# A moving operand in two parts for two up-projections, and another sharing of a depthwise convolution's taps

## The diff under test

Activations of the up-projections lie side by side as `x_two[:, kt, 0]` (hi) and `x_two[:, kt, 1]` (lo). The new `multiply_two` multiplies `w_hi` with both in one matmul of 512 columns and `w_lo` with hi in one of 256. The products with lo come out in a half of their own (the cross half), so a chunk takes four PSUM banks, `sums` and `small` in turn; ScalarE copies the cross half to SBUF and VectorE adds the main half. In the FFN ScalarE scales the newest tap from that sum, where it read PSUM before; in the MLP the ReLU moves into VectorE's squaring. Down-projections use the same banks through `down_sums`. In the convolution ScalarE and GpSimd take 13 taps and VectorE 18; in the last chunk TensorE takes 11, VectorE 12 and GpSimd 8. VectorE joins partial sums 512 columns at a time.

```diff
-POOL_TAPS = 11
-PE_TAPS_LAST = 19
+POOL_TAPS = 13
+POOL_TAPS_LAST = 8
+PE_TAPS_LAST = 11
...
-            x_whole = sb("x_whole", [P, KT, T], scope=s)
-        x_hi = sb("x_hi", [P, KT, T], F32R)
-        x_lo = sb("x_lo", [P, KT, T], F32R)
+            x_whole = sb("x_whole", [P, KT, 2, T], scope=s)
+        x_two = sb("x_two", [P, KT, 2, T], F32R)
+        x_hi, x_lo = x_two[:, :, 0, :], x_two[:, :, 1, :]
...
+        def four(bank):
+
+            if bank == 0:
+                return sums[:, :, :, :].rearrange("p a b n -> p (a b) n")
+            return small[:, :, :]
+
+        def down_sums(i, m):
+            return four(i)[:, 2 * m:2 * m + 2, :]
+
+        def multiply_two(pe, s, bank, before=None):
+
+            pe.wait_ge(bank_read[s.pair], s.reads())
+            to = four(bank)
+            for k in range(s.size):
+                if before is not None:
+                    before(k * UK, (k + 1) * UK)
+                pe.wait_ge(lo_ready, s.rounds(k + 1))
+                for t in range(UK):
+                    kt = k * UK + t
+                    both = x_two[:, kt, :, :].rearrange("p a t -> p (a t)")
+                    for b in range(CH // P):
+                        c = slice(t * CH + b * P, t * CH + (b + 1) * P)
+                        pe.matmul(to[:, b, :], w_hi[:, s.slot(k), c], both, start=kt == 0, stop=False,
+                                  skip_group_check=True)
+                        mm = pe.matmul(to[:, b, 0:T], w_lo[:, s.slot(k), c], x_two[:, kt, 0, :], start=False,
+                                       stop=kt == KT - 1, skip_group_check=True)
+                mm.then_inc(unit_used, 1)
+
+        def cross_half(bank):
+            return four(bank)[:, :, T:]
+
+        def main_half(bank):
+            return four(bank)[:, :, 0:T]
...
-            for n in range(POOL_TAPS):
+            for n in range(pool_taps(c)):
...
         def taps_join(dve, c):
...
-            for b in range(CV_B):
-                o = cv[:, CV_B * c + b, :]
-                dve.tensor_tensor(o, small[:, 2 + c % 2, b * T:(b + 1) * T], o, ALU.add).then_inc(cv_added, 1)
...
+            o = cv[:, CV_B * c:CV_B * (c + 1), :]
+            dve.tensor_tensor(o, dve_sums(c).rearrange("p (b t) -> p b t", t=T), o, ALU.add).then_inc(cv_added, CV_B)
...
+        def taps_join_last(dve, own):
+
             dve.wait_ge(cv_tap, TAPS_ONE * LAST + CV_B * DVE_TAPS_LAST)
+            dve.wait_ge(cv_pooled, POOL_TAPS * LAST + POOL_TAPS_LAST)
+            o = cv[:, CV_B * LAST:, :]
+            own.step(dve.tensor_tensor(o, dve_sums(LAST).rearrange("p (b t) -> p b t", t=T), o, ALU.add))
+            own.wait()
             dve.wait_ge(cv_diag_used, CV_B * PE_TAPS_LAST)
...
+            pe_sums = small[:, 2 + LAST % 2, :].rearrange("p (b t) -> p b t", t=T)
+            dve.tensor_tensor(o, pe_sums, o, ALU.add).then_inc(cv_added, CV_B)
...
-            def last_tap(s, to, f, i, m):
-
+            def newest_tap(s, to, f, i, m):
+
+                act.activation(pad2[:, :, FF_TAPS - 1:], cross_half(m), ACT.Copy).then_inc(ff_cross, 1)
+                act.wait_ge(bank_read[s.pair], s.reads(1))
                 for b in range(4):
                     w = parm_at("ffn_conv", at(2 * FF // P * (FF_TAPS - 1) + FF // P * m + b, (f, KT), (i, 4)))
-                    act.activation(to[:, b, :], chunk_sums(s)[:, b, :], ACT.Copy, scale=w)
+                    ins = act.activation(to[:, b, :], pad2[:, b, FF_TAPS - 1:], ACT.Copy, scale=w)
+                ins.then_inc(ff_newest, 1)
...
-                    last_tap(s, ff_g, f, i, 0)
-                    act.activation(pad2[:, :, FF_TAPS - 1:], chunk_sums(s), ACT.Copy).then_inc(bank_read[s.pair], 1)
+                    newest_tap(s, ff_g, f, i, 0)
...
             square_act(act, CV_C - 3)
-            diag_act(act, RING, CV_B * PE_TAPS_LAST)
+            products_act(act, LAST, 0, POOL_TAPS_LAST)
...
-                        act.activation(ml_r[:, :, :], chunk_sums(s), ACT.Relu).then_inc(bank_read[s.pair], 1)
+                        act.activation(ml_r[:, :, :], cross_half(m), ACT.Copy).then_inc(ml_cross, 1)
...
             def up_taps(s, to, f, i, m):
 
+                dve.wait_ge(ff_cross, at(m + 1, (f, 8), (i, 2)))
+                dve.tensor_tensor(pad2[:, :, FF_TAPS - 1:], main_half(m), pad2[:, :, FF_TAPS - 1:],
+                                  ALU.add).then_inc(bank_read[s.pair], 1)
                 dve.wait_ge(bank_read[s.pair], s.reads(1))
+                dve.wait_ge(ff_newest, at(m + 1, (f, 8), (i, 2)))
...
+                        dve.wait_ge(ml_cross, at(m + 1, (L[0], 4), (i, 2)))
+                        dve.tensor_tensor(ml_r[:, :, :], main_half(m), ml_r[:, :, :], ALU.add).then_inc(bank_read[s.pair], 1)
                         dve.wait_ge(bank_read[s.pair], s.reads(1))
-                        own.step(dve.tensor_tensor(ml_r[:, :, :], ml_r[:, :, :], ml_r[:, :, :], ALU.mult))
+                        own.step(dve.scalar_tensor_tensor(out=ml_r[:, :, :], in0=ml_r[:, :, :], scalar=0.0,
+                                                          in1=ml_r[:, :, :], op0=ALU.max, op1=ALU.mult))
```

More of the change, by code:

```diff
@@ L478, in build_program @@
         silu_done = sem("silu_done")
+        ff_cross = sem("ff_cross")
+        ff_newest = sem("ff_newest")
         ff_split = sem("ff_split")
@@ L520, in build_program @@
         cv_split = sem("cv_split")
+        ml_cross = sem("ml_cross")
         ml_split = sem("ml_split")
@@ L589, in ahead, with multiply @@
             return SLOTS, s.size + (0 if last else SLOTS)
-        def multiply(pe, s, a_hi, a_lo, turned, width=CH, k0=0, before=None, beside=None):
+        def multiply(pe, s, a_hi, a_lo, turned, width=CH, k0=0, before=None, beside=None, to=None):
             if s.chunk >= 2:
@@ L615, in multiply @@
                             first = kt == 0 and b % 2 == 0
-                            steps = [(wh, x_whole[:, kt, :])] if whole else [(wh, ah), (wh, al), (wl, ah)]
+                            steps = [(wh, x_whole[:, kt, 0, :])] if whole else [(wh, ah), (wh, al), (wl, ah)]
                         else:
-                            o = sums[:, s.pair, b, 0:width]
+                            o = sums[:, s.pair, b, 0:width] if to is None else to[:, b, 0:width]
                             ah, al = a_hi[:, k0 + kt, b * P:(b + 1) * P], a_lo[:, k0 + kt, b * P:(b + 1) * P]
@@ L803, in nf_hi_act @@
                     for kt in (2 * g, 2 * g + 1):
-                        to = x_whole[:, kt, :] if u == NF_CONV and g in CV_WHOLE else x_hi[:, kt, :]
+                        to = x_whole[:, kt, 0, :] if u == NF_CONV and g in CV_WHOLE else x_hi[:, kt, :]
                         ins = act.activation(to, nf_x[:, kt, :], ACT.Identity, bias=shift(kt))
@@ L1189, in build_program @@
         mod_spare = sums[:, spot("cross_out", 2).pair, 0, 0:MOD_B]
+        mod_ffn = sums[:, 1, 0, 0:MOD_B]
         def mod_sum(pe, used, to=small[:, 3, 0:MOD_B]):
@@ L1593, in build_program, with pool_taps @@
         LAST = CV_C - 1
-        DVE_TAPS_LAST = TAPS - PE_TAPS_LAST
         DVE_TAPS = TAPS - POOL_TAPS
+        DVE_TAPS_LAST = TAPS - PE_TAPS_LAST - POOL_TAPS_LAST
         TAPS_ONE = CV_B * DVE_TAPS
+        def pool_taps(c):
+            return POOL_TAPS_LAST if c == LAST else POOL_TAPS
         def diag_act(act, first, last):
@@ L1637, in products_act @@
                 for b in range(CV_B):
-                    j = DVE_TAPS + n
+                    j = TAPS - pool_taps(c) + n
                     u, w = pad30[:, c % 2, b, j:j + T], parm("dw", KT * j + CV_B * c + b)
@@ L1660, in pooled, with dve_sums @@
                 ins.then_inc(cv_pooled, 1)
+        def dve_sums(c):
+            return small[:, 2 + min(c, LAST - 1) % 2, :]
         def tap_dve(dve, c, n):
@@ L1665, in tap_dve @@
             u, w = pad30[:, c % 2, b, j:j + T], parm("dw", KT * j + CV_B * c + b)
-            o = cv[:, CV_B * c + b, :] if c == LAST else small[:, 2 + c % 2, b * T:(b + 1) * T]
+            o = dve_sums(c)[:, b * T:(b + 1) * T]
             if n == 0:
                 dve.wait_ge(glu_done, CV_B * (c + 1))
-                if c == LAST:
-                    dve.wait_ge(cv_begun, c - 1)
             if j:
                 dve.wait_ge(cv_tap, TAPS_ONE * c + n - CV_B + 1)
-            if j == 0 and c != LAST:
+            if j == 0:
                 ins = dve.tensor_scalar(o, u, w, None, ALU.mult)
@@ L1682, in taps_join @@
             dve.wait_ge(cv_pooled, POOL_TAPS * (c + 1))
-            for b in range(CV_B):
-                o = cv[:, CV_B * c + b, :]
-                dve.tensor_tensor(o, small[:, 2 + c % 2, b * T:(b + 1) * T], o, ALU.add).then_inc(cv_added, 1)
-        def taps_add(dve):
+            o = cv[:, CV_B * c:CV_B * (c + 1), :]
+            dve.tensor_tensor(o, dve_sums(c).rearrange("p (b t) -> p b t", t=T), o, ALU.add).then_inc(cv_added, CV_B)
+        def taps_join_last(dve, own):
             dve.wait_ge(cv_tap, TAPS_ONE * LAST + CV_B * DVE_TAPS_LAST)
```

(61 more changed lines are left out.)

## What the kernel has to compute

```python
def conv_ffn(hn, w_up, ffn_conv, w_down):
    up = causal_dwconv(hn @ w_up, ffn_conv)          # 3 taps
    gate, val = jnp.split(up, 2, axis=-1)
    return (jax.nn.silu(gate) * val) @ w_down

def _conv_mixer(h, w_in, b_in, dw_w, dw_b, ln_g, ln_b, w_out, b_out):
    u = h @ w_in + b_in
    a, gt = jnp.split(u, 2, axis=-1)
    u = a * jax.nn.sigmoid(gt)
    u = lax.conv_general_dilated(u, dw_w[:, None, :], window_strides=(1,),
        padding=[(CONV_WIDTH - 1, 0)], dimension_numbers=('NWC', 'WIO', 'NWC'),
        feature_group_count=D_MODEL) + dw_b
    u = jax.nn.silu(_layer_norm(u, ln_g, ln_b))
    return u @ w_out + b_out

# in second_block, after the mixer
u = jnp.square(jax.nn.relu(h @ mlp_w1[i]))
x = x + (1.0 + g2[:, None, :]) * (u @ mlp_w2[i])
```

## The kernel as it stood

| | busy us | share of the span | instructions |
|---|---|---|---|
| TensorE | 2648.0 | 97% | 18312 |
| VectorE | 1835.2 | 67% | 2016 |
| ScalarE | 1275.7 | 47% | 1629 |
| GpSimd | 201.9 | 7% | 249 |

### One profiled run, no edit

The page is one execution under the profiler, slowest core; times in us unless marked ns, Lnnn a source line. Parts: engine busy times, 40 slices in busy tenths (PEclk is TensorE's granted clock), DMA queues, the critical chain, the costliest instruction groups (busy, mean ns, idle before and its releaser), DMA issues.

```text
span 2740.3 us, 47131 instructions
## 1 busy us (share of the span) xinstructions
PE 2648.0 (97%) x18312; PEld 2466.9 (90%) x18312; DVE 1835.2 (67%) x2016; ACT 1275.7 (47%) x1629; POOL 201.9 (7%) x249
## 2 busy tenths in 40 slices
PE   7999999999999998999999989997989999999998
PEld 6999998999998887998899879896889898898997
DVE  5675647778778877776577656997665555555554
ACT  6544426533344445554344455665454334343342
POOL 1000000000000000000000002652000000000000
PEclk9999999999999999999999999998999999999999
DMA  5633435888989875776677644442555666666654
GB/s 185 177 116 101 131 96 194 304 288 307 328 305 328 286 257 191 263 240 222 191 260 241 222 139 154 148 153 70 184 155 185 193 184 189 190 181 192 188 184 153
DMA packets 269376, 553.15 MB, mean 202 GB/s; under 512 B 17025, under 2 KB 54962, under 8 KB 267954
## 3 DMA queue, kind: packets, MB, share of 16 engines
q1 hardware_dynamic: 249698, 442.06, 50.4%
q0 software_dynamic: 18720, 102.77, 11.2%
q10 hardware_dynamic: 816, 6.29, 0.6%
HBM read 548.96 MB, written 2.10 MB: 201 GB/s over the span
## 4 chain that ended last, share of the span: by engine, by line
PE 79%; DVE 8%; DMA 6%; ACT 3%; issue 2%; SPq 1%; POOLq 0%; DVEq 0%; ACTq 0%
PE sums L623 71%; DMA mod_raw<-in_mod_w_dram 3%; PE small L1493 3%; DVE w_lo L579 3%; DVE small L1676 2%; DVE mod_acc L1183 1%; ACT w_hi L570 1%; DMA raw<-in_conv_w_in_dram 1%; DMA raw<-in_w_br_dn_dram 1%; PE small L1616 1%; PE small L1195 1%; SPq L637 1%; DMA raw<-in_w_in_dram 1%; PE sums L1229 0%; DMA raw<-in_w_br_sb_dram 0%
## 5 line engine op out<-in xcount | busy, mean ns | idle before, releaser
L579 DVE TENSOR_TENSOR w_lo<-raw,w_hi 128x1024 fp32r<-128x1024 f32 x822 | 1012.5, 1240 | 742.1 <-ACT w_hi L570 739.2
L570 ACT ACTIVATE w_hi<-raw 128x1024 fp32r<-128x1024 f32 x822 | 868.3, 1059 | 1287.3 <-PE sums L623 1154.9
L623 PE MATMUL sums<-x_hi,w_hi 128*128 128x256 f32 x3984 | 1142.2, 287 | 13.8 <-DVE w_lo L579 8.3
L623 PE MATMUL sums<-x_lo,w_hi 128*128 128x256 f32 x3984 | 1131.3, 284 | 0.0
L623 PE MATMUL sums<-x_hi,w_lo 128*128 128x256 f32 x3984 | 1130.9, 284 | 0.0
L623 PEld LDWEIGHTS sums<-x_hi,w_hi 128*128 128x128 f32 x3984 | 768.6, 193 | 22.8 <-DVE w_lo L579 12.3
L623 PEld LDWEIGHTS sums<-x_lo,w_hi 128*128 128x128 f32 x3984 | 769.0, 193 | 1.4 <-issue 1.0
L623 PEld LDWEIGHTS sums<-x_hi,w_lo 128*128 128x128 f32 x3984 | 768.6, 193 | 0.0
L623 PE MATMUL sums<-w_hi,y_hi 128*128 128x512 f32 x928 | 364.9, 393 | 6.6 <-issue 6.4
L623 PE MATMUL sums<-w_hi,y_lo 128*128 128x512 f32 x928 | 363.4, 392 | 0.0
L623 PE MATMUL sums<-w_lo,y_hi 128*128 128x512 f32 x928 | 363.3, 392 | 0.0
(11 more groups left out here) (358 smaller groups left out, 2103.9 us busy)
## 6 DMA issues: line engine op xcount, KB each, us to landing
raw<-in_mlp_w_dram SPq DMA_DIRECT2D x256, 512.0 KB, 4.2
raw<-in_w_in_dram SPq DMA_DIRECT2D x198, 512.0 KB, 4.5
mod_raw<-in_mod_w_dram POOLq DMA_DIRECT2D x128, 768.0 KB, 6.4
raw<-in_w_up_dram SPq DMA_DIRECT2D x128, 512.0 KB, 4.3
raw<-in_w_down_dram SPq DMA_DIRECT2D x64, 512.0 KB, 4.5
raw<-in_conv_w_in_dram SPq DMA_DIRECT2D x128, 256.0 KB, 3.8
raw<-in_w_o_dram SPq DMA_DIRECT2D x32, 512.0 KB, 5.8
raw<-in_conv_w_out_dram SPq DMA_DIRECT2D x32, 512.0 KB, 4.0
```

The costliest lines, as they stand in the source:

```text
L570: act.activation(w_hi[:, s.slot(k), :], raw[:, s.slot(k), :], ACT.Copy).then_inc(hi_ready, 1)
L579: dve.tensor_tensor(w_lo[:, s.slot(k), :], raw[:, s.slot(k), :], w_hi[:, s.slot(k), :].bitcast(F32), ALU.subtract).then_inc(lo_ready, 1)
L623: mm = pe.matmul(o, l, r, start=first and i == 0, stop=end and i + 1 == len(steps), skip_group_check=True)
```

## Expected

TensorE was taken to bound the kernel. Output blocks 27, FFN loss -2, convolution 8 and last chunk 3 sum to 36 us gained, so 2706 us, 8 times in 10 between 2695 and 2720.

## Measured

About level: a run takes 0.31% less time than it did.

The changed kernel takes 2734.0 us (median of 20 runs, 2719.34 to 2748.03), the kernel before 2741.66 us (20 runs beside them, 2734.24 to 2746.88). The ratio is 0.9969, with a 95% interval of 0.9958 to 0.9980: faster by about 8 us, where 36 us had been forecast. The profiled execution took 2725.1 us; it is one of the quicker ones.

The account below looks back on a forecast made before the run.

Parts of the forecast that it names:

- The saving per output block: FFN and MLP up-projections: one wide and one narrow matmul, 0.347 us, replace three narrow, 0.360 us; about 27 us gained.
- The FFN's hand-over: FFN chunk ends: next weight unit ready after 9.5 to 11.2 us, TensorE held about 11 us; some 2 us lost.
- The convolution: Convolution stage: four VectorE taps fewer a chunk, about 1.4 us left by TensorE's work; 8 us gained over six chunks.
- The last chunk's taps: Behind the last convolution chunk: TensorE's taps fall to 11, GpSimd's eight set the end at about 15 us; 3 us gained.
- The MLP: MLP up-projections: 1,024 output blocks, each saving 0.013 us, with more room than the FFN.
- The strongest way to the other side: TensorE stands 3 us at 16 FFN chunk ends (48 us), GpSimd eats convolution's gain: about 2755 us; slower by over 0.2%: 0.04.

## Review

### Why the prediction was wrong, point by point

The forecast was 2706 us, 36 us below the kernel before; it is 2734.0 us, and the ratio of 0.9969 stands for 8 us. The direction was right and the size was not: the gains per output block and in the convolution were put too high, the FFN's loss too low, and only behind the last chunk did the change bring more than forecast. The main cause is that what the change saved on TensorE and VectorE was mostly given back in the same stages. In the FFN, the hand-over between ScalarE and VectorE (ScalarE copies, VectorE adds, ScalarE scales, VectorE does the taps) now makes TensorE wait for its next weight unit after chunk ends; in the convolution, GpSimd's additions hold up VectorE's weight passes. With the cross half left out of the FFN's sum, so that the hand-over falls away, and with GpSimd's additions in seven of eight convolution chunks cut to one column, the kernel took 2698.8 us, where the kernel before took 2739.9 beside it.

- **The saving per output block, forecast at 13 ns.** The step took the pace of a narrow matmul among narrow ones (0.120 us) and of a wide one among wide ones (0.227 us), and added them to 0.347 us. In most stretches a pair takes 0.3533 us, so a block saves 7 ns and not 13. In the others, about three pairs in ten of the changed kernel's profile, it takes 0.3467 us, just the sum. Through 2,048 blocks that makes about 17 us in that profile, an estimate from its two paces and their shares, in place of 27. With the narrow matmul made wide as well, every matmul ran at 0.2269 us, so a wide one by itself costs no more; with neighbours in different banks 256 pairs took 90.4 us, as in the change; with four wide and then four narrow ones they took 89.8 us. The slower pace shows only where the widths are mixed, yet mixing alone does not bring it: with the hand-over left out, one FFN half ran at 0.3467 us throughout and the other, with the same instructions, at 0.3533. What decides between the two stays open, and so does why grouping gives back less than half.
- **The FFN's hand-over, forecast to fit with 2 us lost.** The step reckoned that the fifth of a chunk's eight weight units would be ready after 9.5 to 11.2 us, while the four units made ahead keep TensorE for about 11 us. They keep it for 11.1 to 11.3 us, but after a gate chunk TensorE begins the fifth unit only 11.9 us after the chunk's start, or later, in all eight such chunks of each of six profiles. There a VectorE pass of other work, 1.8 us of modulation sums (`mod_acc`), which the step does not name, stands between ScalarE's copy and the sum: ScalarE waits 3.4 us for the sum, and VectorE then 2.1 us for the scaled tap. TensorE stops for 0.4 to 1.0 us each time. After a value chunk no such pass stands in between, ScalarE waits 1.6 us, and the fifth unit is in time unless a weight transfer was late; then TensorE stops for 1.5 to 3.0 us, up to three times in a profile. Whether the short stops would go with the `mod_acc` pass moved behind the hand-over, no run tested. The late transfers come with the hand-over: in the FFN's up-projection ScalarE waited 1.9 us for up weights before the change, 37 to 61 us with the hand-over, and 4.9 us without it. The FFN's up-projection runs in two halves. They took 376.4 us before; four profiles with the change's FFN code show 372.9, 374.6, 379.5 and 383.2 us, in the mean 377.6. The pace alone would have made them 7 us shorter at 0.3533 us a pair. With the hand-over gone they took 366.0 us, without one stop for a weight unit; 3.4 us of that gain is the quicker pace that one half happened to take. This also goes with single times that spread over 29 us (2719 to 2748) where the kernel before spreads over 13.
- **The convolution, forecast 8 us shorter.** The step counted four VectorE taps fewer a chunk, at 0.40 us, and asked of GpSimd only whether its 13 additions fit into a chunk. They fit. But the 43 passes that make `w_lo`, which read both operands from SBUF, went from 1537 to 1787 ns: 10.8 us, against 11.9 us of taps saved. The stage went from 237.4 to 239.2 us. VectorE never waits for GpSimd's sums there, so it is not that the 13 additions end too late. With all of GpSimd's additions in seven chunks cut to one column the passes took 1218 ns and the stage 220.6 us; with ScalarE's two extra products cut instead it stayed at 239.2 us. That the passes took 1537 ns before the change, and 1240 ns in the mean over the kernel, was in the profile and could have been read as GpSimd's price. The Trainium skill has the rule: in "SBUF — State Buffer", section "SBUF: two separate sides", VectorE and GpSimd share a pair of ports, and a VectorE instruction with two SBUF inputs and a GpSimd instruction that reads SBUF exclude each other, while one that needs only VectorE's own pair does not wait. The traces agree: 250 ns more for the passes, and nothing for the taps (478 and 477 ns), which read one operand from PSUM.
- **The last chunk's taps, forecast 3 us shorter.** The stretch from the first diagonal tap to the first output matmul went from 28.7 to 22.7 us, 6 us. GpSimd's eight additions were taken at 1.735 us each and took 1.4 us (11.2 us in all). So TensorE's own 12.7 us of taps, which ended half a microsecond after GpSimd, set the end, where the step had taken GpSimd to set it at about 15 us.
- **The MLP.** There VectorE has time to spare, no hand-over stops TensorE, and the stage went from 728.7 to 720.6 us: what the slower pace gives, 4 x 1.7 us, and a little more because the first of the four up-projections ran at 0.3467 us a pair.

The terms as the profiles show them are -8 us in the MLP, -6 behind the last chunk, about +1 in the convolution and about +1 in the FFN: -12 us, near the 8 us of the times. The stages ahead of the FFN, which the change leaves alone, start it anywhere between 1071 and 1080 us, so a few microseconds of a single profile mean nothing. The strongest way to the other side had both culprits right, with the hand-over stopping TensorE and GpSimd eating the convolution's gain. It put them at 49 us above the forecast, with a stop of 3 us at each of 16 chunk ends; the result lies 28 us above it, the pace of the pairs included. It expected GpSimd to end too late, and GpSimd acts through the length of VectorE's passes instead. What stays open is why the weight transfers come later in some executions than in others.

### What to carry to other kernels

Before work goes to GpSimd, compare the length of VectorE's passes with two SBUF operands while GpSimd runs and while it rests: the difference, times their number, is the price, and here it was the whole gain. When TensorE lives on a fixed number of units made ahead, add every engine-to-engine wait of a chunk end to the chain that makes the next unit, also the other work that stands in that engine's order between two of its links, and take a result within 1 us of the reserve as a stop. The pace of a matmul held among matmuls of its own width; measure a mixed pair, in more than one stretch, before counting on the sum.

### What was not expected of the hardware

A wide and a narrow matmul by turns take one of two paces, with the same instructions at the same full clock: 0.3467 us a pair, the sum of the two paces from uniform runs (0.2268 and 0.1201 us), or 0.3533 us, 6.5 ns more. A stretch mostly keeps its pace until TensorE next stops; both occur whichever banks the neighbours write. Four and four take 0.3506 us a pair. And a VectorE pass of 128x1024 with both operands in SBUF takes 1.21 to 1.23 us with GpSimd at rest and up to 2.2 us beside its additions.
